# Low parts and token sums ahead of rotations, row copies by ScalarE, a norm row spread by TensorE, retention steps at other blocks

### What does this kernel compute?

```python
hn = rmsnorm(h, norm_mix_w)
proj = hn @ w_in                                   # 1024 -> 3*512 + 4*512
xt, b_gate, c_gate, q, k, v, g = jnp.split(proj, IN_SPLITS, axis=-1)
ucat = jnp.concatenate([conv_hist, c_gate * xt], axis=1)
conv_out = b_gate * (conv_w[0]*ucat[:, :T] + conv_w[1]*ucat[:, 1:T+1] + conv_w[2]*ucat[:, 2:])
qh, kh, vh = rotary(heads(q), pos), rotary(heads(k), pos) * HD**-0.5, heads(v)
o, new_state = retention_seq(qh, kh, vh, ret_state, lead)   # chunkwise, decay per head, 4 heads of 128
ret_out = silu(g) * groupnorm(o) * ret_gn_w
h = h + concat([conv_out, ret_out]) @ w_out
h = h + square(relu(rmsnorm(h, norm_ffn_w) @ w_up)) @ w_down
y = rmsnorm(h, norm_final_w)
```

### What does the change do?

The norm weight row is loaded as one row of 4 KB, multiplied by a column of ones on TensorE, and copied by VectorE to all partitions; before, the DMA spread it. ScalarE copies the transposed row tiles in fp32 for the token sums, so GpSimd no longer adds high and low parts; the third piece gets buffers of its own, where the rotation tables lie later, and the tables are loaded after the sums are stored. ScalarE's and VectorE's first run take the token sums in another order. In the first run of a head the low parts of the weight sums stand ahead of rotations. The retention steps UB, tA and sB move to other blocks. In the last head the third part of the output projection's operands is split earlier.

```diff
@@ -84,7 +84,7 @@
 X_ORDER = [0, 3, 1, 4, 2, 5, 6, 7, 8]
 
 AFTER = {(1, "D0"): ["kC"], (1, "P1"): ["kA"], (1, "P2"): ["UC"], (1, "D1"): ["UA"], (1, "P6"): ["sC"], (1, "P5"): ["sA", "oC"],
-         (1, "P7"): ["oA"], (1, "P4"): ["kB"], (2, "D0"): ["tC"], (2, "P1"): ["UB"], (2, "P2"): ["tA", "sB"], (2, "D1"): ["oB"],
+         (1, "P7"): ["oA"], (1, "P4"): ["kB"], (2, "D0"): ["tC", "UB"], (2, "P1"): ["tA"], (2, "P2"): ["sB"], (2, "D1"): ["oB"],
          (2, "P7"): ["tB"]}
 STEPS = [name for place in AFTER.values() for name in place]
 NS = len(STEPS)
...
@@ sync engine @@
+            sp.dma_start(norm_row[:, :], norm_mix_w[0:1, :]).then_inc(normx_in, 16)
             load_x(0)
-            sp.dma_start(normx[:, :], norm_mix_w[0:1, :].broadcast_to([P, D])).then_inc(normx_in, 16)
...
             for n in range(PIECES):
                 sp.wait_ge(hpart_sum, n + 1)
                 for a in range(4):
-                    sp.dma_start(tx_dram[a, :, :, n * P:(n + 1) * P], h_parts[n % 2][a].rearrange("p (k c) -> p k c", k=4)).then_inc(hpart_out[n % 2], 16)
...
+                    sp.dma_start(tx_dram[a, :, :, n * P:(n + 1) * P], h_parts[n][a].rearrange("p (k c) -> p k c", k=4)).then_inc(hpart_out, 16)
+            sp.wait_ge(hpart_out, 64 * PIECES)
+            sp.dma_start(cos_t[:, :], c_cos).then_inc(rope_in, 16)
+            sp.dma_start(sin_t[:, :], c_sin).then_inc(rope_in, 16)
...
@@ -811,9 +814,18 @@
                                ps[T1(t)[b]][:, 0:4 * n].rearrange("p (k c) -> p k c", k=4),
                                ACT.Copy).then_inc(hn_hi_ready, 1)
 
+            def raw_half(t, b):
+                if t:
+                    act.wait_ge(xt_done, 2 * t + b + 1)
+                else:
+                    act.wait_ge(hn_ready, 2)
+                act.activation(h_parts[t // 2][[[0, 3], [2, 1]][t % 2][b]], ps[T1(t)[b]][:, :], ACT.Copy).then_inc(hraw_ready, 1)
+
             def hi_parts(t):
-                hi_half(t, 0)
-                hi_half(t, 1)
+                for b in range(2):
+                    if t < 2 * PIECES:
+                        raw_half(t, b)
+                    hi_half(t, b)
 
             def wv_hi_part(k):
                 act.wait_ge(wv_in[k], 16)
...
@@ -841,6 +853,8 @@
                 wv_hi_part(k)
             hi_parts(1)
             root(2)
+            raw_half(0, 0)
+            raw_half(0, 1)
             take_v(0)
             root(3)
             hi_parts(2)
...
@@ -855,6 +869,8 @@
                 if t == 6:
                     for name in ("A11", "A12", "A21", "A22"):
                         w_high(0, 0, name)
+                if t == XTILES - 1:
+                    tx_high("T1")
                 take_v(t)
 
             def take_tap(i, r, name):
...
@@ -949,8 +965,6 @@
                 if not (first and r == 0):
                     w_high(i, r, "A22")
                 w_high(i, r, "S3")
-                if first and r == 0:
-                    tx_high("T1")
                 if r == 1:
                     evict(i, "g", "D0")
                 steps("D0")
...
@@ -987,6 +1001,9 @@
                         split_out(2)
                         split_out(3)
                         mid_high(1)
+                        split_out(4)
+                        split_out(5)
+                        mid_high(2)
                     tap0(i, 1)
                     tap0(i, 2)
                 if r == 1:
...
@@ -1340,13 +1357,14 @@
             dve.sem_inc(s_end_out, 1)
             dve.memset(eps[:, :], EPS).then_inc(eps_ready, 1)
             dve.memset(on[:, :, :], 0.0).then_inc(warm_ready, 1)
+            dve.memset(ones_row[:, :], 1.0).then_inc(row_ready, 1)
 
             def normed(t):
                 n = xrows(t)
                 dve.wait_ge(sd_ready, t + 1)
                 link(dve.reciprocal(small[0:n, t % 4, 2:3], small[0:n, t % 4, 1:2]))
                 if t == 0:
-                    dve.wait_ge(normx_in, 16)
+                    dve.wait_ge(row_ready, 2)
                 dve.scalar_tensor_tensor(xr[0:n, t % 4, :], xr[0:n, t % 4, :], small[0:n, t % 4, 2:3], normx[0:n, :],
                                          ALU.mult, ALU.mult).then_inc(xn_ready, 1)
...
@@ -1378,6 +1396,8 @@
                 link(dve.tensor_tensor(rot[64:128, 0:n], bank[0:64, 0:n], sin_t[64:128, col:col + n], ALU.mult))
                 return dve.tensor_tensor(dst[:, at:at + n], dst[:, at:at + n], rot[:, 0:n], ALU.add)
 
+            dve.wait_ge(normx_done, 1)
+            dve.tensor_copy(normx[:, :], pp[3][:, :]).then_inc(row_ready, 1)
             normed(0)
             wv_lo_part(0)
             wv_lo_part(1)
...
@@ -1399,6 +1419,7 @@
                     normed(t + 1)
             w_low(0, 0, "A11")
             w_low(0, 0, "A12")
+            tx_low("T1", 1)
             dve.wait_ge(rope_in, 32)
 
             def block_sum(i, r, name):
...
@@ -1533,32 +1554,41 @@
 
                 w_low(i, r, "A21")
                 w_low(i, r, "A22")
-                if r != 1:
-                    evict(i, "kxc"[r], "D0")
+                if r == 2:
+                    evict(i, "c", "D0")
                 steps("D0")
+                steps("P1")
                 if first and r == 0:
-                    tx_low("T1", 1)
+                    evict(i, "k", "D0")
                     tx_low("T2", 2)
-                steps("P1")
                 block_sum(i, r, "C11")
                 w_low(i, r, "S2")
-                if r != 1:
-                    evict(i, "kxc"[r], "C11")
+                if r == 0 and not first:
+                    evict(i, "k", "D0")
+                elif r == 2:
+                    evict(i, "c", "C11")
                 steps("P2")
                 w_low(i, r, "S1")
+                if first and r == 0:
+                    tx_low("T3", 3)
+                    w_low(i, r, "S3")
+                    evict(i, "k", "C11")
+                    w_low(i, r, "S4")
+                    tx_low("T4", 4)
+                elif r == 0:
+                    evict(i, "k", "C11")
+                    w_low(i, r, "S3")
+                    w_low(i, r, "S4")
+                else:
+                    steps("D1")
+                    w_low(i, r, "S3")
+                    w_low(i, r, "S4")
                 if r == 0:
                     evict(i, "q", "D1")
-                steps("D1")
-                w_low(i, r, "S3")
-                w_low(i, r, "S4")
-                if first and r == 0:
-                    tx_low("T3", 3)
                 if more:
                     w_low_next(i, r, "A11")
                 steps("P6")
                 steps("P5")
-                if first and r == 0:
-                    tx_low("T4", 4)
                 if last and r == 2:
                     split_out(0)
                     split_out(1)
...
@@ -1588,6 +1618,9 @@
                         split_out(2)
                         split_out(3)
                         mid_low(1)
+                        split_out(4)
+                        split_out(5)
+                        mid_low(2)
                     conv(i, 1)
                     evict(i, "b", "C22")
                     conv(i, 2)
...
@@ -1930,21 +1963,14 @@
                 pool.tensor_tensor(parts[3], parts[3], parts[1], ALU.subtract).then_inc(part_sum, 1)
 
             def token_parts(n):
-                buf = h_parts[n % 2]
-                pool.wait_ge(hn_ready, 4 * n + 4)
-                if n >= 2:
-                    pool.wait_ge(hpart_out[n % 2], 64 * (n // 2))
-                for a, (second, half) in enumerate([(0, 0), (1, 1), (1, 0), (0, 1)]):
-                    sl = (slice(None), slice(4 * half, 4 * half + 4), slice((n + 3 * second) * P, (n + 3 * second + 1) * P))
-                    pool.tensor_tensor(buf[a].rearrange("p (k c) -> p k c", k=4), hn_hi[sl].bitcast(F32), hn_lo[sl].bitcast(F32),
-                                       ALU.add).then_inc(hpart_step, 1)
-                pool.wait_ge(hpart_step, 7 * n + 4)
+                buf = h_parts[n]
+                pool.wait_ge(hraw_ready, 4 * n + 4)
                 pool.tensor_tensor(buf[0], buf[2], buf[0], ALU.subtract).then_inc(hpart_step, 1)
-                pool.wait_ge(hpart_step, 7 * n + 5)
+                pool.wait_ge(hpart_step, 3 * n + 1)
                 pool.tensor_tensor(buf[2], buf[1], buf[2], ALU.subtract).then_inc(hpart_step, 1)
-                pool.wait_ge(hpart_step, 7 * n + 6)
+                pool.wait_ge(hpart_step, 3 * n + 2)
                 pool.tensor_tensor(buf[1], buf[1], buf[0], ALU.subtract).then_inc(hpart_step, 1)
-                pool.wait_ge(hpart_step, 7 * n + 7)
+                pool.wait_ge(hpart_step, 3 * n + 3)
                 pool.tensor_tensor(buf[3], buf[3], buf[1], ALU.subtract).then_inc(hpart_sum, 1)
 
             def weight_sums(i, r):
...
@@ -2052,6 +2077,9 @@
                 pe.wait_ge(xn_ready, t + 1)
                 if t >= 3:
                     pe.wait_ge(hn_ready, 2 * (t - 1))
```

(32 more changed lines are left out.)

### What does the profiler show before the change?

How to read it: one execution, slowest core, us unless ns; L and a number is a source line. 1 busy time by engine, 2 the same in 40 slices (tenths; PEclk the granted TensorE clock), 3 DMA queues, 4 the chain that set the end, 5 groups by cost and what they waited for, 6 DMA issues and landing times.

```text
span 1189.2 us, 20818 instructions
## 1 busy us (share of the span) xinstructions
PE 1166.3 (98%) x6346; PEld 1063.0 (89%) x6346; DVE 933.3 (78%) x1629; ACT 541.2 (46%) x1128; POOL 396.1 (33%) x294
## 2 busy tenths in 40 slices
PE   8999999999999999999999999999999999999998
PEld 6889999999999788979889989989988998998996
DVE  6567696786877764389988898898898889889877
ACT  6543325334334442364345336435534534543556
POOL 4812122111121024444433333343343433334313
PEclk9999999999999999999999999999999999999999
DMA  8341111121112442330220121021022012102204
GB/s 303 106 149 37 41 49 36 44 62 37 43 36 66 158 136 71 109 122 27 63 62 27 53 71 50 20 71 53 20 68 62 26 53 62 48 30 71 62 27 151
DMA packets 99715, 82.66 MB, mean 70 GB/s; under 512 B 9937, under 2 KB 82641, under 8 KB 99681
## 3 DMA queue, kind: packets, MB, share of 16 engines
q1 hardware_dynamic: 99536, 81.99, 22.1%
q10 hardware_dynamic: 144, 0.26, 0.1%
HBM read 70.95 MB, written 11.28 MB: 69 GB/s over the span
## 4 chain that ended last, share of the span: by engine, by line
PE 76%; DVE 6%; issue 3%; POOL 1%; DMA 1%; ACT 1%; DVEq 0%; SPq 0%; POOLq 0%; ACTq 0%
PE pp L2039 23%; PE pp L2041 23%; PE pp L2040 23%; PE pp L2045 2%; PE pp L2046 2%; DVE mid L1451 1%; PE pp L2251 1%; DVE i_lo_A L1318 1%; DMA i_raw_A<-in_w_in 1%; DVE i_lo_S L1318 1%; PE pp L2159 1%; PE pp L2170 0%; PE pp L2169 0%; DVE mid L1454 0%; DVE rot L1378 0%
## 5 line engine op out<-in xcount | busy, mean ns | idle before, releaser
L1718 DVE TENSOR_TENSOR h<-pp,h 128x512 f32<-128x512 f32 x420 | 267.8, 682 | 6.0 <-PE pp L2041 5.9
L2039 PE MATMUL pp<-do_hi,fo_hi 128*128 128x512 f32 x452 | 177.1, 392 | 1.9 <-DVE fo_lo L1711 1.9
L2041 PE MATMUL pp<-do_hi,fo_lo 128*128 128x512 f32 x452 | 176.4, 390 | 0.0
L2040 PE MATMUL pp<-do_lo,fo_hi 128*128 128x512 f32 x452 | 176.3, 390 | 0.0
L2041 PE MATMUL pp<-mid_hi,fo_lo 128*128 128x384 f32 (+1 forms) x528 | 170.0, 322 | 0.0
L2039 PE MATMUL pp<-mid_hi,fo_hi 128*128 128x384 f32 (+1 forms) x528 | 170.0, 322 | 0.0
L2040 PE MATMUL pp<-mid_lo,fo_hi 128*128 128x384 f32 (+1 forms) x528 | 169.9, 322 | 0.0
L1045 ACT ACTIVATE fo_hi<-fo_flat 128x512 fp32r<-128x512 f32 x124 | 75.7, 624 | 115.9 <-DMA fo_flat<-in_w_up 59.4
L1667 DVE TENSOR_TENSOR fo_lo<-fo_flat,fo_hi 128x512 fp32r<-128x512 f32 x124 | 101.4, 840 | 7.0 <-ACT fo_hi L1045 7.0
L2039 PEld LDWEIGHTS pp<-do_hi,fo_hi 128*128 128x128 f32 x452 | 84.8, 188 | 22.7 <-DVE fo_lo L1711 3.0
L2041 PEld LDWEIGHTS pp<-do_hi,fo_lo 128*128 128x128 f32 x452 | 84.9, 188 | 18.1
(11 more groups left out here) (287 smaller groups left out, 2792.6 us busy)
## 6 DMA issues: line engine op xcount, KB each, us to landing
fo_flat<-in_w_up SPq DMA_DIRECT2D x64, 256.0 KB, 2.8
do_raw<-in_w_down SPq DMA_DIRECT2D x49, 256.0 KB, 3.5
i_raw_A<-in_w_in SPq DMA_DIRECT2D x48, 256.0 KB, 3.0
xr<-in_x_prompt SPq DMA_DIRECT2D x8, 512.0 KB, 6.4
do_hraw<-in_w_down SPq DMA_DIRECT2D x15, 256.0 KB, 2.5
tx_raw_T<-tx_parts SPq DMA_DIRECT2D x3, 768.0 KB, 5.9
xt_parts<-fo_hraw SPq DMA_DIRECT2D x9, 256.0 KB, 2.9
xt_raw<-xt_parts SPq DMA_DIRECT2D x3, 768.0 KB, 8.6
```

What stands on the lines that cost most here:

```text
L1718: dve.tensor_tensor(h_part(p, q), bank_of(p, q)[:, :], h_part(p, q), ALU.add).then_inc(dve_add, 1)
L2039: pe.matmul(out, a_hi, b_hi, start=start, stop=False, skip_group_check=again)
L2040: pe.matmul(out, a_hi, b_lo, start=False, stop=False, skip_group_check=again)
L2041: return pe.matmul(out, a_lo, b_hi, start=False, stop=stop, skip_group_check=again)
```

### How long did it take before?

| | before |
|---|---|
| median of the runs | 1188.68 us |
| profiled execution's own time | 1190.94 us |
| span of the profile | 1189.2 us |
| TensorE matmul busy | 1166.3 us (98%) |
| VectorE busy | 933.3 us (78%) |
| ScalarE busy | 541.2 us (46%) |
| GpSimd busy | 396.1 us (33%) |

### What did the forecast say?

TensorE, busy 98% of the span, bounds the kernel, so only its idle time can be won. Savings of 2.3, 2.4, 1.2 and 1.0 us make 6.9; less 2.2 for the start, 4.7 us, so 1184.0 us (range 1180.8 to 1187.0).

### Did it help?

Change in run time: +0.15%.

The changed kernel takes 1191.27 us (median of 20 runs, 1189.47 to 1193.91), against 1190.03 us for the kernel before in the same 20 rounds. The ratio is 1.0015, 95% interval 1.0008 to 1.0021: a little slower, where 4.7 us less had been forecast.

A forecast was written before the change was run, and what follows sets the result against it.

The forecast's parts named there:

- the moved retention steps: Before the second batch of scores: state update one block earlier frees its bank, so all four waits, 2.4 us, go.
- The start: First normalisation: two fp32 products and VectorE's copy delay it up to 3.8 us; 2.2 us charged, an earlier clock rise helping.
- Low weight sums: First run of a head: the part of 4.1 us of waits behind the rotations goes, 1.2 us won.
- Token sums: A first-run product behind VectorE's rotations: with low parts of T2, T3 and T4 ahead, its 2.3 us wait goes entirely.
- Output projection: Before the output projection: 1.0 us of the 1.5 us wait is won.
- The one sentence on the other side: Full 3.8 us at the start, plus new waits behind ScalarE's twelve added copies and the rotations put off, leaves 1189 us.
- the slow end of the range: Whole kernel: a bad start and half the waits won give 1187.0 us.
- the fast end of 1180.8 us: Whole kernel: everything won and a small start cost give 1180.8 us.

### Why was the prediction wrong?

**The main cause: the moved retention steps exchanged four short waits for four longer ones.** The prediction took the 2.4 us that TensorE waited before the second batch of scores and let them go entirely, since the state update that held their bank came a block earlier. It did not ask what the step that moved along with it would meet. The retention steps use two banks in turn, so tA, the transposes of the first output batch, writes the bank that still holds the result of tC, the transposed output of the running frames. In the first head TensorE had written that result by 127.14 us; VectorE read it only at 131.51 us, because its own list had two low parts (3.37 us) and the eviction of block D0 first. At its old place, after P2, the third block of the run, tA came 0.3 us after the release; after P1, the second block, TensorE waited 1.5 to 2.6 us in every head, 7.2 us in all. With the steps alone put back in the changed kernel the time fell from 1191.27 to 1186.14 us; with the steps alone moved in the kernel before it rose by 4.0 us to 1194.01 us. And with VectorE reading tC's result (and taking the state update) first, the table staying as changed, the waits vanished and the kernel took 1183.79 us. The term was set at -2.4 us and measured +4.0 to +5.1 us. The saving that it named is real: the kernel with the read put first is 2.4 us faster than the one with the steps put back. What failed is that the move brought new waits of some 7 us along, which the sum did not have.

The Trainium skill, "PSUM — Partial Sum Buffer", section "Engine vs sequencer instructions", says that VectorE's queue is strictly first in, first out and that matmuls start and complete in program order. The trace agrees on both sides: VectorE left the result of tC standing for 4.4 us behind its low parts, and the products of P2 stood 1.68 us behind tA, which they don't need.

**The start was the right mechanism, too small.** The prediction charged 2.2 us for spreading the norm row by TensorE and VectorE and named 3.8 us as the worst. The first product of the first head came 2.94 us late, and with the row spread by the DMA again, and nothing else undone, it came 3.14 us earlier and the kernel took 1187.61 us, 3.7 us less. VectorE had waited 0.66 us for the DMA's copy and begun at 6.59 us; the replacement put 2.33 us of products and a copy of 1.23 us one behind the other on that path. The prediction hoped that the added products would bring the clock up sooner and give some of it back. They did bring it up: the granted clock was 1.00 from 6.2 to 9.5 us. But TensorE then stood still for 1.95 us behind the copy and the normalisation, the clock was 0.50 from 10 to 16 us, and the transposes still took 1.97 us. With the state update and tC's read taken first, a kernel with the same start, the products took 3.78 us and the first head began at 72.66 us, later still: this loss differs between executions.

**Low weight sums: too small.** For the low parts of the weight sums ahead of the rotations in the first run of a head 1.2 us were counted. The same products gained 1.57, 1.48 and 1.60 us in heads 1 to 3, 4.7 us, although the list of waits had only about 0.6 us in each. The list counts a wait from the modelled end of the last product (0.34 us after its start, where the next one normally starts after 0.175 us) and leaves short delays out. In head 1 a wait listed as 0.27 us had made its product 0.43 us later and the next ones 0.10 us more, and delays of 0.2 and 0.3 us before two other products stand in no such entry.

**Token sums: the wait went, but most of it came back.** The wait of 2.3 us before a product of the first head's first run was to go entirely, and it went. In the profile of the kernel before 1.6 us more went with it, since the products behind it had run at half the clock. But the rotations that were put off now hold others: a block waited 1.3 us for a block sum that stands behind a token sum's low part and a rotation of q on VectorE, and the transposes of k 0.5 us for the last rotation. Of 3.95 us won 1.68 us stayed. And the half clock was that execution's own: with the steps alone moved in the kernel before, the same wait left the clock at 1.00, and against that trace the first two runs of head 0 after are only 0.2 us shorter (51.79 against 52.00 us). So this term gave 0.2 to 1.7 us of the 2.3 us.

**Output projection: 1.7 us against 1.0 us.** The wait of 1.5 us before its products went.

**The rest of the sum.** With both losing parts put back the kernel took 1182.07 us, 7.8 us below before. The prediction had 4.5 us for those parts (6.9 less the 2.4 of the steps), so apart from the steps and the start it was too careful, not too bold. The one sentence on the other side named new waits, but looked for them at ScalarE's copies and the rotations; the copies cost nothing that the trace shows, the rotations cost the 1.3 and 0.5 us above, and the steps weren't named. Nor does the slow end of the range follow from the prediction's own terms: a bad start of 3.8 us and half of the 6.9 us give 1189.0 us and not 1187.0 us, and for the fast end of 1180.8 us no sum is given. What stays open: the exact size of the start's and the token sums' terms, since both depend on when the clock rose and fell in an execution, and what the kernel takes with the row spread by the DMA and tC's result read first, which was not run.

### What carries over to other kernels?

When a step is moved earlier on the engine that sets the time, list every buffer that it writes and find when that buffer's last reader is done, in the reader's own list: a wait that leaves one step can come back larger on the step beside it. Where two buffers are used in turn, moving one user moves its partner's deadline too; put the read that frees a bank at the head of the reader's list rather than behind work that nobody waits for yet. And before a transfer is replaced with engine work, compare the wait that it causes (0.66 us here) with the time at which the replacement can be done.

### What did the runs show of the hardware?

In these traces TensorE's clock, once up, stayed there behind waits of up to 1.8 us. Of five longer waits (1.95 to 2.55 us) four brought it down and one did not; four of the five are shown here, and the fifth is the one at the start of the changed kernel with the steps put back, where it fell too. Busy time in stretches (the stretch, its length, busy time and instructions of PE, PEld, DVE, ACT, POOL, then the granted clock, the DMA share and GB/s), first of the kernel after at the start, around its wait of 1.95 us before 10.56 us:

```profile
6.20:9.50 3.30, 2.41 (x6) 0.67 (x4) 1.57 (x3) 1.54 (x3) 0.00 (x0) 1.00 1.03 392
10.00:16.00 6.00, 5.44 (x17) 4.68 (x18) 5.26 (x9) 4.25 (x9) 0.00 (x0) 0.50 1.10 366
```

The kernel before in head 0, the product that ended its wait of 2.34 us and the stretches behind it:

```profile
86.65 0.66 PE L2039 MATMUL pp<-tx_hi_T,i_hi_S 128*128 128x384 f32 x1 [2.34 <-DVE tx_lo_T L1328]
```

```profile
87.00:89.00 2.00, 2.00 (x7) 2.00 (x7) 1.77 (x2) 0.00 (x0) 0.00 (x0) 0.50 0.00 0
90.00:92.00 2.00, 2.00 (x13) 2.00 (x12) 1.41 (x3) 0.00 (x0) 1.30 (x1) 1.00 0.00 0
```

The kernel after, behind its wait of 2.55 us in head 3:

```profile
368.60:371.40 2.80, 2.80 (x11) 2.80 (x12) 1.82 (x5) 0.00 (x0) 0.00 (x0) 0.50 0.08 23
```

And the kernel before with the steps alone moved, the same product of head 0 and the stretch behind it:

```profile
86.62 0.41 PE L2039 MATMUL pp<-tx_hi_T,i_hi_S 128*128 128x384 f32 x1 [2.33 <-DVE tx_lo_T L1328]
```

```profile
87.00:89.00 2.00, 2.00 (x14) 2.00 (x13) 1.75 (x2) 0.00 (x0) 0.00 (x0) 1.00 0.00 0
```

The granted clock of 0.50 is 1.2 of 2.4 GHz. Behind the two waits in the heads it lasted some 3 us, and products of 384 columns followed each other at 0.32 instead of 0.175 us. So in the profile of the kernel before the wait of 2.34 us cost 3.95 us in all, while the same wait of 2.33 us at full clock cost 1.5 us less: that first run took 24.53 us instead of 26.00 us. Head 3's third run lost 2.86 us, where the others lost 1.1 to 1.2 us, by the clock and by a wait about 1 us longer. The length of a wait alone doesn't tell here whether the clock falls.

VectorE's low parts of 128x512 took 0.68 us alone and about 1.76 us each while GpSimd formed sums. The Trainium skill, "SBUF — State Buffer", section "Who interferes with whom", says that a VectorE instruction with two inputs in SBUF contends with a GpSimd instruction that reads SBUF; the trace agrees, since the same pair took 3.37 us beside GpSimd's sums and 1.85 us when the last of these ended during its first half.
